# Returns that start earlier, and w_out cast once into DRAM: a hybrid decoder layer

**Profiler page.** The page is one execution under the profiler, slowest core; times in us unless marked ns, Lnnn a source line. Parts: engine busy times, 40 slices in busy tenths (PEclk is TensorE's granted clock), DMA queues, the critical chain, the costliest instruction groups (busy, mean ns, idle before and its releaser), DMA issues.

```text
span 738.3 us, 11210 instructions; the slowest of 8 cores (728.3 to 738.3 us)
## 1 busy us (share of the span) xinstructions
PE 638.9 (87%) x3254; PEld 291.3 (39%) x3254; DVE 436.5 (59%) x630; ACT 387.1 (52%) x585; POOL 184.2 (25%) x228
## 2 busy tenths in 40 slices
PE   5689999998999999999984387749999899999691
PEld 2234444443444444444431132314444544445340
DVE  0487267766767677777978865312365454563365
ACT  3383486665777676768885744512143233343142
POOL 1365013131231312223214866532400000000000
PEclk9899999999999999999997778979999899899797
DMA  8966334559452372527201465798702321320203
GB/s 191 242 140 84 70 54 59 88 97 136 78 87 52 54 116 46 95 37 128 40 15 34 78 127 94 141 160 191 232 1 71 128 72 16 105 100 1 85 30 117
DMA packets 47738, 68.20 MB, mean 92 GB/s; under 512 B 10128, under 2 KB 23824, under 8 KB 47632
## 3 DMA queue, kind: packets, MB, share of 16 engines
q0 software_dynamic: 19616, 28.88, 26.9%
q1 hardware_dynamic: 28064, 38.61, 18.5%
HBM read 79.15 MB, written 10.83 MB: 122 GB/s over the span
## 4 chain that ended last, share of the span: by engine, by line
PE 60%; SPq 10%; DVE 8%; DMA 6%; ACT 6%; issue 6%; POOL 1%; DVEq 0%; ACTq 0%; POOLq 0%
PE psg L407 24%; SPq L1270 9%; PE psg L492 7%; PE psg L441 7%; PE psg L490 6%; PE psg L502 6%; DMA xf<-xT_p 3%; PE psg L431 3%; DMA T<-taps 2%; PE psg L506 1%; DVE uT L859 1%; DMA cvb<-cvb 1%; PE psg L468 1%; DVE hb L971 1%; PE psg L449 1%
## 5 line engine op out<-in xcount | busy, mean ns | idle before, releaser
L407 PE MATMUL psg<-uT,ring 128*128 128x512 bf16 x1024 | 237.6, 382 | 4.9 <-DVE uT L859 4.7
L407 PEld LDWEIGHTS psg<-uT,ring 128*128 128x128 bf16 x1024 | 99.1, 98 | 125.9 <-issue 13.5
L468 PE MATMUL psg<-uT,ring 128*128 128x512 bf16 x256 | 67.7, 425 | 32.9 <-DVE cvb L942 32.8
L1142 POOL TENSOR_TENSOR asq<-aa 128x512 f32<-128x512 f32 x32 | 33.2, 1036 | 246.9 <-ACT aa L686 246.9
L441 PE MATMUL psg<-vI,T 128*128 128x512 bf16 x288 | 66.8, 378 | 3.1 <-DMA T<-taps 3.1
L492 PE MATMUL psg<-mixB,cvb 128*128 128x512 bf16 x256 | 65.3, 401 | 0.0
L948 DVE TENSOR_TENSOR hb<-psg,hb 128x512 f32<-128x512 f32 x32 | 22.0, 689 | 72.4 <-PE psg L490 63.9
L719 ACT ACTIVATE mixB<-hb 128x512 bf16<-128x512 f32 x24 | 15.1, 629 | 82.7 <-DVE hb L948 82.7
L468 PEld LDWEIGHTS psg<-uT,ring 128*128 128x128 bf16 x256 | 26.2, 106 | 70.3 <-issue 49.3
L942 DVE TENSOR_TENSOR cvb<-psg,cvb 128x512 bf16<-128x512 f32 x32 | 21.1, 683 | 48.8 <-DMA cvb<-cvb 48.8
L658 ACT ACTIVATE bxt<-psg 128x512 bf16<-128x512 f32 x32 | 42.6, 1331 | 10.9 <-PE psg L407 10.9
(11 more groups left out here) (193 smaller groups left out, 1063.7 us busy)
## 6 DMA issues: line engine op xcount, KB each, us to landing
ring<-w_in POOLq DMA_DIRECT2D x40, 256.0 KB, 8.1
T<-taps POOLq DMA_DIRECT2D x32, 288.0 KB, 5.9
hb<-xT_p SPq DMA_DIRECT2D x32, 256.0 KB, 6.9
yT_p<-hb SPq DMA_DIRECT2D x32, 256.0 KB, 2.3
xf<-xT_p SPq DMA_DIRECT2D x6, 1024.0 KB, 23.5
vI<-vch SPq DMA_DIRECT2D x128, 32.0 KB, 1.9
cvb<-cvb SPq DMA_DIRECT2D x128, 32.0 KB, 4.2
cvb<-w_out POOLq DMA_DIRECT2D x12, 256.0 KB, 5.9
```

The costliest lines, as they stand in the source:

```text
L407: i = pe.matmul(ps[:], lhsT=w[:, kc * 128:(kc + 1) * 128], rhs=uT[:, kc, nt * TN:(nt + 1) * TN], start=(kc == 0), stop=(kc == 7))
L468: i = pe.matmul(ps[:], lhsT=slot_of(p)[:, kc * 128:(kc + 1) * 128], rhs=uT[:, kc, nt * TN:(nt + 1) * TN], start=(kc == 0), stop=(kc == 7))
L1142: pool.tensor_tensor(out=a2[u % 2][:], in0=aa[u % 2][:], in1=aa[u % 2][:], op=ALU.mult).then_inc(p_a2, 1)
```

**Timings so far.**

| what | value |
|---|---|
| time, median of 3 runs | 740.04 us |
| the profiled execution: its own time | 740.52 us |
| its span, slowest core | 738.3 us |
| TensorE busy | 638.9 us (87%) |
| VectorE busy | 436.5 us (59%) |
| ScalarE busy | 387.1 us (52%) |
| GpSimd busy | 184.2 us (25%) |
| SyncE's queue in the chain that ended last | 10% |
| GpSimd's DMA queue, share of 16 engines' span | 26.9% |
| mean granted TensorE clock | 0.941 |

**Task.**

```python
u = rmsnorm(h, g_norm)
z = u @ w_in                            # 1024 -> 5120
a_val, a_glu, a_gate, b_x, b_gate = split(z, 1024)
v = a_val * sigmoid(a_glu)
v = causal_dwconv(v, buf_a, w_dw_a)     # 31 taps, per channel
v = silu(layernorm(v, ln_g, ln_b)) * silu(a_gate)
xb = causal_dwconv(b_x, buf_b, w_conv_b)  # 4 taps
r = sigmoid(xb @ w_r + b_r); i = sigmoid(xb @ w_i + b_i)   # 8 heads
log_a = -8 * r * softplus(-lam); a = exp(log_a)
h_t = a_t * h_(t-1) + sqrt(1 - a_t**2) * (i_t * xb_t)      # scan
yb = h_t * silu(b_gate)
h = h + concat([v, yb]) @ w_out         # 2048 -> 1024
h = h + (p @ w_pe) * sigmoid(h @ w_pg)
y = rmsnorm(h, g_final)
```

**Patch.**

- The sums of squares of the input tiles, all on GpSimd before, are shared by GpSimd and VectorE.
- Three small statistics of the samples (input, layer norm, final norm) are summed over the chunks by VectorE, and TensorE does one matmul in place of 8 or 16. Two of them stand one output block later.
- In units 24 to 30 `conv_b(u)` is issued before `bx(u + 1)`. Gates 0 and 1 go ahead of the last gates of the recurrence in unit 31.
- Blocks 0 to 3 are centred behind unit 29, 4 to 7 in unit 30; GpSimd rescales both groups in unit 30, and ScalarE puts blocks 0 to 3 through Silu there.
- w_out is cast by GpSimd's queue into a bf16 scratch in DRAM, one of 16 pieces in each of slots 5 to 20, and loaded from there by SyncE's queue between the returns. The loads of w_pg wait for the last return.
- The first weight loads wait for other pieces of x, and a small Ln is set ahead of the last root, with which its table is loaded.

```diff
@@ -59,6 +59,8 @@
     for u in range(NU):
         if u < NU - 1:
             use(24 + (u + 1) // 4, (u + 1) % 4, u)
+        if u == NU - 1:
+            use(16, 0, u)
         for c, nt in A_AT[u]:
             use(c, nt, u)
             use(8 + c, nt, u)
...
@@ -385,16 +396,14 @@
                         i = pe.matmul(ps[:], lhsT=ones32[:], rhs=xsq[0][kc][:], start=(kc == 0), stop=(kc == 7))
                 else:
                     for j in range(4):
-                        pe.wait_ge(p_xadd, 4 * (t - 1) + j + 1)
+                        pe.wait_ge(*((p_xadd, 2 * t - 1 + j) if j < 2 else (v_xadd, 2 * t - 3 + j)))
                         i = pe.matmul(ps[:], lhsT=ones32[:], rhs=xsq[t % 2][2 * j][:], start=(j == 0), stop=(j == 3))
                 i.then_inc(e_xs, 1)
 
             def xstat_s():
                 ps = bank(("xs",))
-                pe.wait_ge(a_smp, A_S["sqx"])
-                for kc in range(8):
-                    i = pe.matmul(ps[:, 0:NS], lhsT=ones32[:], rhs=xsqs[:, kc, :], start=(kc == 0), stop=(kc == 7))
-                i.then_inc(e_smp, 1)
+                pe.wait_ge(v_smp, V_S["xr"])
+                pe.matmul(ps[:, 0:NS], lhsT=ones32[:], rhs=xsum[:], start=True, stop=True).then_inc(e_smp, 1)
 
             def inproj(j, nt, key, done):
                 n = POS[j]
...
@@ -527,13 +536,9 @@
                 i.then_inc(e_smp, 1)
 
             def sample_stats():
-                pe.wait_ge(v_smp, V_S["sq"])
+                pe.wait_ge(v_smp, V_S["cr2"])
                 ps = bank(("sst",))
-                for c in range(8):
-                    pe.matmul(ps[:, 0:NS], lhsT=ones32[:], rhs=cs[:, c, :], start=(c == 0), stop=(c == 7))
-                for c in range(8):
-                    i = pe.matmul(ps[:, NS:2 * NS], lhsT=ones32[:], rhs=csq[:, c, :], start=(c == 0), stop=(c == 7))
-                i.then_inc(e_smp, 1)
+                pe.matmul(ps[:, 0:2 * NS], lhsT=ones32[:], rhs=csum[:], start=True, stop=True).then_inc(e_smp, 1)
 
             def mixed_s():
                 pe.wait_ge(v_smp, V_S["mB"])
...
@@ -560,11 +564,9 @@
                 i.then_inc(e_smp, 1)
 
             def y_stat_s():
-                pe.wait_ge(a_smp, A_S["sqy"])
+                pe.wait_ge(v_smp, V_S["yr"])
                 ps = bank(("yss",))
-                for c in range(8):
-                    i = pe.matmul(ps[:, 0:NS], lhsT=ones32[:], rhs=sqs[:, c, :], start=(c == 0), stop=(c == 7))
-                i.then_inc(e_smp, 1)
+                pe.matmul(ps[:, 0:NS], lhsT=ones32[:], rhs=ysum[:], start=True, stop=True).then_inc(e_smp, 1)
 
             def a_unit(c, nt):
                 inproj(c, nt, ("av", c, nt), e_av)
@@ -582,18 +584,24 @@
                 a_unit(1, t)
             bx(0)
             for u in range(NU):
-                if u < NU - 1:
+                late = not A_AT[u] and u > 0
+                if u < NU - 1 and not late:
                     bx(u + 1)
                 conv_b(u)
+                if u < NU - 1 and late:
+                    bx(u + 1)
                 if u == 29:
                     channel_stats()
+                if u == NU - 1:
+                    gate(0)
+                    gate(1)
                 for c, nt in A_AT[u]:
                     a_unit(c, nt)
                 for i_ in CONV_AT[u]:
                     conv_a(i_)
                 gates(u)
                 inproj(32 + u // 4, u % 4, ("bg", u), e_bg)
-            for n in range(NU):
+            for n in range(2, NU):
                 gate(n)
             held.clear()
             for s in range(NT):
@@ -601,13 +609,13 @@
                     mixed(s, m)
                     if (s, m) == (0, 6):
                         sample_gates()
-                    if (s, m) == (1, 5):
+                    if (s, m) == (1, 6):
                         sample_stats()
                     if (s, m) == (3, 0):
                         mixed_s()
                     if (s, m) == (3, 3):
                         embed_s()
-                    if (s, m) == (3, 5):
+                    if (s, m) == (3, 6):
                         y_stat_s()
                     if s > 0 and m == 1:
                         for k in range(8):
@@ -741,7 +749,7 @@
                 ps = bank_of[("ys", s)]
                 act.wait_ge(e_ys, s + 1)
                 act.activation(out=ps[:], in_=ps[:], func=AF.Ln, scale=1.0 / D, bias=EPS).then_inc(a_lny, 1)
-                act.wait_ge(a_lny, s + 1)
+                act.wait_ge(a_lny, s + 1 + (s == 3))
                 if s > 0:
                     act.wait_ge(v_y, 8 * s)
                 act.activation(out=rby[:], in_=ps[:], func=AF.Exp, scale=-0.5).then_inc(a_rby, 1)
@@ -787,9 +795,12 @@
                     act.activation(out=rstd[:], in_=rstd[:], func=AF.Ln, bias=EPS).then_inc(a_lnv, 1)
                     act.wait_ge(a_lnv, 1)
                     act.activation(out=rstd[:], in_=rstd[:], func=AF.Exp, scale=-0.5).then_inc(a_rstd, 1)
+                if u == 30:
+                    for n in range(4):
+                        silu_ln(n)
             gate_sqrt(NU - 2)
             gate_sqrt(NU - 1)
-            for n in range(8):
+            for n in range(4, 8):
                 silu_ln(n)
             for n in range(NU):
                 silu_gate(n)
...
@@ -848,6 +859,7 @@
                 tanh_pg(3, k)
                 if k > 0:
                     square_y(3, k - 1)
+            act.activation(out=ms[:, 2, :], in_=rbys[:], func=AF.Ln).then_inc(a_lny, 1)
             square_y(3, 7)
             root_y(3)
 
@@ -858,6 +870,12 @@
                 for kc in range(8):
                     dve.scalar_tensor_tensor(out=uT[:, kc, t * TN:(t + 1) * TN], in0=xf[t][:, kc, :], scalar=vcol(V_GN, kc),
                                              in1=rbc[t % 2][:], op0=ALU.mult, op1=ALU.mult).then_inc(v_uT, 1)
+
+            def add_sq(t):
+                for j in range(2, 4):
+                    dve.wait_ge(a_sqx, 8 * t + 2 * j + 2)
+                    dve.tensor_tensor(out=xsq[t % 2][2 * j][:], in0=xsq[t % 2][2 * j][:], in1=xsq[t % 2][2 * j + 1][:],
+                                      op=ALU.add).then_inc(v_xadd, 1)
 
             def uT_scale_s():
                 dve.wait_ge(d_xs, 16)
@@ -981,15 +999,23 @@
             dve.tensor_tensor(out=der[:, D_T3, :], in0=der[:, D_T3, :], in1=der[:, D_T2, :], op=ALU.add).then_inc(v_dec, 1)
             dve.wait_ge(v_dec, 2)
             dve.tensor_scalar(out=der[:, D_S1, :], in0=der[:, D_T3, :], scalar1=-4.0, scalar2=None, op0=ALU.mult).then_inc(v_dec, 1)
+            dve.wait_ge(a_smp, A_S["sqx"])
+            dve.tensor_reduce(out=xsum[:], in_=over_c(xsqs), axis=mybir.AxisListType.X, op=ALU.add).then_inc(v_smp, 1)
             uT_scale(0)
             uT_scale_s()
+            add_sq(1)
             for t in range(NT):
                 if t < NT - 1:
                     uT_scale(t + 1)
+                if t < NT - 2:
+                    add_sq(t + 2)
                 glu(0, t)
                 glu(1, t)
             for u in range(NU):
                 xb_bias(u)
+                if u == 30:
+                    for n in range(4, 8):
+                        center(n)
                 if u >= 2:
                     lru(u - 2)
                 if u == 29:
@@ -1001,8 +1027,8 @@
                     gather_stats(i_)
                 b_first(u)
                 bg_silu(u)
-                if u >= 30:
-                    for n in range(4 * (u - 30), 4 * (u - 29)):
+                if u == 29:
+                    for n in range(4):
                         center(n)
             for n in range(8, 12):
                 center(n)
@@ -1058,7 +1084,11 @@
                         dve.tensor_tensor(out=cs[:], in0=cs[:], in1=bc(vecs_sb[:, V_BDW, :]), op=ALU.add).then_inc(v_smp, 1)
                         dve.wait_ge(v_smp, V_S["cs2"])
                         dve.tensor_tensor(out=csq[:], in0=cs[:], in1=cs[:], op=ALU.mult).then_inc(v_smp, 1)
-                    if (s, m) == (1, 6):
+                        dve.tensor_reduce(out=csum[:, 0:NS], in_=over_c(cs), axis=mybir.AxisListType.X, op=ALU.add).then_inc(v_smp, 1)
+                        dve.wait_ge(v_smp, V_S["sq"])
+                        dve.tensor_reduce(out=csum[:, NS:2 * NS], in_=over_c(csq), axis=mybir.AxisListType.X,
+                                          op=ALU.add).then_inc(v_smp, 1)
+                    if (s, m) == (1, 7):
                         dve.wait_ge(a_smp, A_S["msq"])
                         dve.scalar_tensor_tensor(out=ms[:, 2, :], in0=bank_of[("sst",)][:, NS:2 * NS], scalar=1.0 / D, in1=ms[:, 1, :],
                                                  op0=ALU.mult, op1=ALU.subtract).then_inc(v_smp, 1)
@@ -1094,6 +1124,9 @@
                                                  op1=ALU.mult).then_inc(v_smp, 1)
                         dve.wait_ge(v_smp, V_S["pp"])
```

(87 more changed lines are left out.)

**Outcome.** The kernel now needs 0.69% more time.

The changed kernel took 745.89 us (median of 7 runs), the kernel before 740.5 us beside it (7 runs); the ratio is 1.0069, 95% interval [1.0047, 1.0092]. It is slower by 0.7%, where 714 us were forecast. The profiled execution took 747.28 us, its slowest core 745.7 us from first to last instruction.

A forecast was written before the change was run, and what follows sets the result against it. It took SyncE's return transfers to bound the gates and TensorE the output stage. Gains of 9 (returns), 9 and 6 (statistics), 3 (start), 2 (convolution) and 1 us (table load), less 3 (casts), sum to 27 us: 714 us, range 704 to 728.

The forecast's parts named there:

- w_out's loads: Among the return transfers: ten w_out loads on SyncE's queue cost 6 us of issue, while the casting loads leave that stretch.
- The earlier first return: Before the last gates: first return 10 us earlier, less 6 us issue, last landing 3 to 4 not 8.79 us; together about 9.
- The start: Start of the kernel: the 4.9 us wait for GpSimd's sums, now shared with VectorE, and a smaller statistic gain 3 us.
- Convolution ahead of the projection: Units 24 to 30: issuing the convolution before the projection gains about 2 us.
- The casts into DRAM: 16 casts join a queue that already made TensorE wait 3.1 us for taps: 3 us lost.
- the worst case: DRAM casts delay taps and weights 2 to 3 us in each of 16 slots, 40 us, ending near 753; slower given 0.04.
- The small statistics: Output stage: one matmul after a VectorE sum, one block later, replaces tiny float32 matmuls and shortens waits; about 9 and 6 us.
- the table load of the tail: End of the kernel: moving the table load out of the tail gains 1 us.

**Why the prediction was wrong.**

The prediction put 714 us (704 to 728); measured were 745.89 us. The main cause is that the last six of the sixteen w_out loads are issued behind the last return transfer and land together with the burst of w_pg loads, so that the output product, begun at 509.7 us, has its last piece of w_out only at 529.9 us: the first output block and what follows it take 17.4 us longer in the mean of the cores, some 2 us of which are not w_out's. With w_out's loading alone put back the kernel took 728.03 us.

- **w_out's loads were counted as issue time alone** ("cost 6 us of issue"; "the casting loads leave this stretch"). That step failed. The issue was sized rightly (6.4 us measured), but the sum had no term for when the loads land that are issued last, though the first output block needs all sixteen: the last landed 18.2 us after the block's first matmul, where it had been 15.9 us ahead of it. With two loads instead of six behind the last return, the time from the first to the second output block fell from a median of 19.6 us to 10.3 us (3.5 us before the change); with w_pg put off it fell to 11.5 us, and the wait moved on to w_pg. The Trainium skill, page "Trainium Kernel Development and Optimization", section "Key Constraints", says that transfers issued from different engines' queues run on the same 16 DMA engines and interleave; the run with w_pg put off agrees, in which the gap shrank though nothing of SyncE's queue had changed.
- **The earlier first return** was forecast as 10 us earlier, against 6 us of issue and with 5 us saved on the landing of the last return, for a sum of 9 us. Measured were 8.3 us between unit 31's cast and the last gate. The size came out, but by another return: the landing of 8.79 us, issued at 486.14 us, belongs to the seventh of eight groups, and the last gates wait for that one. Its first transfer went 10.9 us earlier against unit 31, its last was issued 8.1 us later in the stream, and its landing took 4.4 us less (6.2 to 1.85 us, means); that makes 7.2 us, and the last gates ran 1.1 us faster behind it. With w_out's loading as before this stretch takes 96.7 us, almost the same as 95.2 in the changed kernel (103.5 before the change): the gain comes from the earlier rescaling, and the lighter landing was paid for with issue time.
- **The start**, forecast to gain 3 us, lost 9.2 us. The step took a wait for GpSimd as if sharing its work removed it. VectorE was busy scaling the tile before, in program order; the sums went behind that scaling, and the root of tile 3's input norm (tiles counted from 0) came 16.9 us after tile 2's, where it had been 11.6 us (means). With the sums alone back, the start was 5.0 us shorter in the mean (4.1 in the median) and the kernel took 739.38 us. With the first weight loads put back as well (and w_out's loading and the order in the units) it was as short as before the change (79.0 us, before 79.2). Put back alone, the weight loads gave 3.0 us in the median, hardly more than the 2.8 us over which four kernels with the same start scatter. How the later weight loads make it late stays open: ScalarE got the second half of tile 1 of x 1.2 us later in the mean (32.4, not 31.2 us).
- **Convolution ahead of the projection**, forecast to gain 2 us, lost 4.2 us in units 24 to 31. With the old order back, together with w_out's loading and the start, the stretch took 57.5 us, against 58.0 before and 62.2, and with w_out's loading alone back 61.4. So the order costs there. That it does so by making ScalarE, the fuller engine there, wait is shown in part: of 4.9 us more idle time on ScalarE the wait for its first operand makes 1.0 us.
- **The casts into DRAM** were forecast to cost 3 us, at worst 40 us in all. Units 0 to 24 took 260.3 us in the mean of the five kernels with the casts and 257.8 us in the three without, nearly all of it where TensorE waits for taps. The term was about right, as far as these few executions tell; the worst case did not come, as units 10 to 24 show nothing of the casts.
- **The small statistics** were forecast at 9 and 6 us, with 1 us for the table load of the tail, and the time from tile 0's output statistic to tile 1's fell by 11.3 us, that from there to the end, tail included, by 7.7 us. No run undid them alone, but in these stretches nothing else was changed but the table load, and the rows agree: where the 5.6 us of small matmuls had stood (the prediction read 5.4), 0.4 us remain, and the granted clock there is 1.00 instead of 0.62.

**What to carry to other kernels.**

When loads are moved from one queue to another, write down when the last one is issued, what is issued beside it, and who needs it; issue time was here the smaller part of their price (6.4 us against some 14 us). Ask of a long landing which transfer it is and who waits for that one, as the last row of a stream isn't always the last transfer. Work handed to an engine with spare time is done at its place in that engine's order, so a low share of busy time says nothing on when it is done: look for what stands ahead of it in the program. An order that helps one engine must be checked at the fullest engine of that stretch, and a change of many parts should be read stretch by stretch, since here 27 us of gain hid behind 32 us of loss.

**What the runs showed of the hardware.**

- On the slowest core of the changed kernel, 256 KB from the bf16 scratch landed in 2.8 to 3.2 us (medians) between 400 and 500 us, while the DMA engines were mostly a tenth to two tenths busy, and in 13.0 us for the last one in the burst. With the burst put off, the last one took 5.3 us (median of the cores).
- The 32 KB returns landed in a median of 1.9 us when GpSimd's casting loads were out of the way, and 4.2 us beside them (slowest cores); but their issue, 0.58 us each, set the pace of the stream, so the shorter landing counted only once, at the group that the last gates wait for.
- VectorE's scaling of a 128x512 block of the input costs 0.75 us alone and up to 1.77 us while GpSimd adds. In total it took 33.2 us before and 28.0 us in the changed kernel; with the sums alone put back it took 29.2 us, so moving them is only a part of the difference (slowest cores). The Trainium skill, page "SBUF — State Buffer", section "SBUF: two separate sides", says that a VectorE instruction with two SBUF inputs and a GpSimd instruction that reads SBUF lock each other out of a shared port pair; the traces agree in direction. The 5.2 us were on VectorE and did not reach the end, as the sums came late.
